# One ring of ten weight buffers for an expert layer, and its last steps in another order

## The chip, the cores and the metric

The kernel runs on one core of a Trainium2 chip. The metric is the device time of one execution in microseconds. Three runs of the kernel before took 1271.21, 1271.64 and 1274.15 us; the median is 1271.64.

## What is computed

One decoder layer in float32, for 256 prompt tokens (16 meta tokens ahead of them) and 8 sampled tokens. The first part is attention and pooling; the change leaves it as it is. The second part is a layer of 32 experts, of which each token takes its best four, and a final norm. Cut to what matters:

```python
logits = t @ w_router + b_router
top_v, top_i = lax.top_k(logits, 4)
gates = softmax(top_v)
# for each expert e and the tokens that chose it:
gu = xb @ w_gate_up[e] + b_gate_up[e]          # 1024 -> 2048
gate = minimum(gu[:, :1024], 7.0)
up = clip(gu[:, 1024:], -7.0, 7.0)
act = gate * sigmoid(gate * 1.702)
ye = ((up + 1.0) * act) @ w_down[e] + b_down[e] # 1024 -> 1024
y = sum over the four experts of gate_weight * ye
x = x + y
y_prompt, y_sample = rmsnorm(x, final_norm_g)
```

Each expert's w_gate_up is 8 MiB and its w_down 4 MiB, in float32, and every expert is read.

## The kernel before

Five engines each have their own program; semaphores order them. SP (SyncE) issues nearly all loads, ACT (ScalarE) and DVE (VectorE) take products out of PSUM, PE (TensorE) multiplies. All data lie in one SBUF tensor, `arena`; PSUM is `ps`, eight banks of 512 columns. A float32 product stands in the trace as two MATMUL records.

The expert part runs over 16 pairs of experts. A pair (`pair`, L911 on PE, L1191 on ACT, L1586 on DVE) has 64 rows for each of its two experts, of which 8 are the sampled tokens. Its weights come in twelve chunks of 2 MiB, 128 partitions x 4096: chunks 0 to 7 are w_gate_up, 8 to 11 w_down; an even chunk belongs to the first expert of the pair, an odd one to the second. PE uses them two at a time. For c = 0 to 3 it multiplies the gathered tokens `xg` with chunks 2c and 2c + 1 (L949; 16 products, 32 records in the trace); behind c = 0 come the products that add b_gate_up (L960). It then gathers the tokens of the next pair (L907). ACT and DVE make the hidden rows (L1601 to L1612, L1207), PE turns them round (L971), and two groups of down products follow (L1000, chunks 8 and 9, then 10 and 11). `pickT` spreads the result over the tokens (L1012 the first 512 columns, L1016 the other 512), and DVE adds it to x (L1628). DVE also adds the sampled rows of the pair, weighted, into `y_sample` (L1623): 72 rows in which the two experts' sampled rows still stand apart.

The chunks go through six slots of 16 KiB a partition (`slot`), chunk c into slot c modulo 6. SP waits for `slot_free` of the slot, which PE counts up with the last product on it. In the first pair three spare buffers take chunks 6, 7 and 8, so these have no slot; the next pair's chunks 0 to 2 follow ahead of chunks 9 to 11. The slots overlap buffers of the first part of the kernel: slots 0 to 3 hold the gate weights of the mixers, 4 and 5 w_out. So the first loads wait for those: L379 for the mixers, L381 and L382 for projection and stores, L388 for w_out, L390 for the router (`top_ready`). SP's queue is in order.

In the last pair the products with b_down, weighted by the gates (`gatesT`), come between the two down groups (L983) and start the sums in PSUM. Behind the last pair DVE, ACT, SP and PE read `most`, the largest number of tokens of one expert, and go through all pairs again if it is over 56; with these inputs it is not. Then PE adds up the sampled rows (L1036, `fold64` sums the two experts' rows) with their b_down (L1037), DVE copies them out (L1673), the squares and means of three tiles of x are taken (L1238, L1243 on ACT, L1651 on DVE), ACT takes roots (L1246), and DVE scales each tile (L1665). SP stores three pieces (L408, L410).

Of the kernel before, what the change touches and what calls it, by code (L numbers as in the profile page):

```python
# [14 lines left out]
ALU = mybir.AluOpType  # L15
# [36 lines left out]
NSLOT = 6  # L52
# [18 lines left out]
def build(nc, a, o):  # L71
    with ExitStack() as ctx:
# [16 lines left out]

        ring0 = take(NSLOT * SLOT)  # L90
        slot = [at(ring0 + SLOT * c, SLOT) for c in range(NSLOT)]
# [14 lines left out]
        assert cache0 + NBUF * PAGES * (C + R) + NB * C <= ring0 + NSLOT * SLOT  # L106
# [4 lines left out]
        w_p = slot[5].rearrange("p (k n) -> p k n", k=KD)  # L111
# [3 lines left out]
        start = take(NT * D)  # L115
        xn = at(start, NT * D).rearrange("p (t d) -> p t d", t=NT)
        x_in = xn
        vals = xn
        h2 = xn
# [7 lines left out]
        mT = at(start, KD * TQ).rearrange("p (k t) -> p k t", k=KD)  # L127
        start = take(CT * H * NO)
        norm2_start = start
# [6 lines left out]
        w_pool = at(take(G * 256), G * 256).rearrange("p (g n) -> p g n", g=G)  # L136
        start = take(3 * T)
        r_bc = at(start, 2 * T).rearrange("p (k t) -> p k t", k=2)
# [4 lines left out]
        ones = at(take(P), P)  # L143
        vrow = at(take(P), P)[0:VECS, :]
        vecT = at(take(VECS), VECS)
        small = at(take(64), 64)
# [8 lines left out]
        overlay = top[0]  # L155
# [39 lines left out]
        y_short = r_bc.rearrange("p k t -> p (k t)")[:, 0:512]  # L195

        top_front = top[0]
        top[0] = overlay
        lg = at(take(NT * NE), NT * NE).rearrange("p (t e) -> p t e", t=NT)
        top8 = at(take(NT * 8), NT * 8).rearrange("p (t e) -> p t e", t=NT)  # L200
        rt = at(hT0 + 3 * D, 4 * NT * NE).rearrange("p (n t e) -> p n t e", n=4, t=NT)
        sel = at(take(NT * NE), NT * NE).rearrange("p (t e) -> p t e", t=NT)
        rank = at(take(QT * NE), QT * NE).rearrange("p (t e) -> p t e", t=QT)
        gates = at(take(NT * NE), NT * NE).rearrange("p (t e) -> p t e", t=NT)
        most = at(take(2), 2)
        most_i = at(take(2), 2).bitcast(I32)
        pick = at(take(QT * P), QT * P).rearrange("p (t u s) -> p t u s", t=QT, u=2)
        pickg = at(take(QT * P), QT * P).rearrange("p (t u s) -> p t u s", t=QT, u=2)
        pickT = at(hT0 + 4 * D, QT * P).rearrange("p (t n) -> p t n", t=QT)
        sample_gate = at(take(NP), NP)  # L210
# [96 lines left out]
        def _(sp):  # L307
# [59 lines left out]
            def load_slots(p, n, chunks):  # L367

                for c in chunks:
                    s = c % NSLOT  # L370
                    sp.wait_ge(slot_free[s], 2 * n + 1 + c // NSLOT)
                    load(p, c, slot[s], in_chunk[s])
# [1369 lines left out]
```

## Time and profile before

| | us |
|---|---|
| median of the runs | 1271.64 |
| the profiled execution | 1275.13 |
| its span | 1273.3 |
| PE busy in it | 1159.5 |
| DVE busy | 329.1 |
| ACT busy | 157.6 |

The profile is of one execution. Its span runs from its first instruction to its last; its own time is 1.8 us more than that. The page cuts the span into 40 slices of 31.8 us and gives for each the busy share of each engine, the clock that TensorE was granted and what the DMA engines moved. The timeline lists instructions in order of time: start, length, engine, line of the kernel, operation, what it writes and reads, count; in brackets the idle time of the engine before it and what ended it. PEld is the weight load of PE, which runs beside it.

### The profile page before, as it was taken

To read this page: it belongs to the slowest core of one execution; us is meant where nothing else is said; L and a number is where in the kernel's file an instruction comes from. 1 tells how busy PE (TensorE), PEld (TensorE's weight loads), DVE (VectorE), ACT (ScalarE), POOL (GpSimd) and SP (SyncE) were. 2 spreads that over 40 slices of the span, in tenths; PEclk is the share of its full clock that TensorE was granted. 3 is DMA by queue.
4 is the path that set the end of the run, shared out by engine and by line. 5 is a ranking of instruction groups with operands and counts; after the bars stand their busy time and mean duration, and the time that the engine had idled before them with its cause. 6 is when DMAs were issued, how large, how long until landed. Compare 5 with 4: busy or idle time off the path is not lost. (4 is left out here: it accounts for less than half of the span.)

```text
span 1273.3 us, 14579 instructions
## 1 busy us (share of the span) xinstructions
PE 1159.5 (91%) x5969; PEld 549.8 (43%) x5969; DVE 329.1 (26%) x576; ACT 157.6 (12%) x309; POOL 39.4 (3%) x62
## 2 busy tenths in 40 slices
PE   5999999999999988989898989889898989898976
PEld 3767767755444333434243433334333434333321
DVE  2244446544032121212031221212121302112123
ACT  2224322212110000101010100000010101000001
POOL 3051100000000000000000000000000000000000
PEclk9999999999999999999999999999999999999988
DMA  9366470466689999999999999999999999999990
GB/s 325 98 211 238 151 229 35 184 237 243 261 346 404 429 429 428 429 428 428 428 429 429 429 428 429 428 428 428 428 429 428 428 428 428 428 428 428 428 384 36
DMA packets 46794, 448.64 MB, mean 352 GB/s; under 512 B 4514, under 2 KB 14286, under 8 KB 21029
## 3 DMA queue, kind: packets, MB, share of 16 engines
q1 hardware_dynamic: 44645, 428.75, 80.8%
q0 software_dynamic: 1792, 18.88, 3.9%
q10 hardware_dynamic: 328, 0.60, 0.2%
q8 instruction: 21, 0.34, 0.1%
q14 instruction: 8, 0.07, 0.0%
HBM read 446.76 MB, written 1.68 MB: 352 GB/s over the span
## 5 line engine op out<-in xcount | busy, mean ns | idle before, releaser
L949 PE MATMUL ps<-arena 128*64 128x512 f32 x2048 | 470.3, 613 | 68.2 <-DMA arena<-in_w_gate_up 61.0
L949 PEld LDWEIGHTS ps<-arena 128*64 128x64 f32 x2048 | 164.0, 141 | 362.2 <-issue 352.5
L1000 PE MATMUL ps<-arena 128*64 128x512 f32 x1024 | 227.8, 598 | 10.0 <-DMA arena<-in_w_down 5.2
L1044 ACT ACTIVATE arena<-ps 128x512 f32<-128x512 f32 (+11 forms) x177 | 94.7, 555 | 401.1 <-PE ps L1000 219.3
L1601 DVE TENSOR_SCALAR arena<-ps 128x512 f32<-128x512 f32 x32 | 22.1, 692 | 470.8 <-PE ps L949 470.8
L1000 PEld LDWEIGHTS ps<-arena 128*64 128x64 f32 x1024 | 77.6, 137 | 149.7 <-issue 149.2
L1207 ACT ACTIVATE arena<-arena 128x512 f32<-128x512 f32 x32 | 20.2, 630 | 546.8 <-DVE arena L1601 546.8
L1623 DVE SCALAR_TENSOR_TENSOR arena<-arena 72x1024 f32<-72x1024 f32 x16 | 20.5, 1280 | 243.4 <-ACT arena L1044 243.4
L907 PEld LDWEIGHTS ps<-arena 128*128 128x128 f32 x512 | 58.4, 192 | 13.1 <-issue 12.2
L907 PE MATMUL ps<-arena 128*128 128x128 f32 x512 | 61.4, 278 | 0.1
L790 PE MATMUL ps<-arena 128*128 128x264 f32 x256 | 59.6, 387 | 0.0
L790 PEld LDWEIGHTS ps<-arena 128*128 128x128 f32 x256 | 47.6, 190 | 8.2 <-issue 0.6
L1628 DVE TENSOR_TENSOR arena<-arena,ps 128x1024 f32<-128x1024 f32 x32 | 37.6, 1217 | 11.8 <-PE ps L1016 11.8
L1612 DVE TENSOR_TENSOR arena<-arena 128x512 f32<-128x512 f32 x32 | 34.1, 1067 | 1.1
L629 PE MATMUL ps<-arena 128*128 128x128 f32 x256 | 32.6, 275 | 0.6 <-issue 0.6
L1012 PE MATMUL ps<-arena 128*128 128x512 f32 x64 | 31.7, 618 | 0.0
L1016 PE MATMUL ps<-arena 128*128 128x512 f32 x64 | 30.1, 592 | 0.0
L629 PEld LDWEIGHTS ps<-arena 128*128 128x128 f32 x256 | 27.9, 140 | 5.0 <-issue 4.9
L773 PE MATMUL ps<-arena 128*128 128x512 f32 x64 | 28.4, 597 | 0.0
L1476 DVE RECIPROCAL arena<-arena 128x528 f32<-128x528 f32 x8 | 27.6, 3455 | 0.3
L1363 DVE COPY arena<-ps 128x512 f32<-128x512 f32 x32 | 21.5, 688 | 20.6 <-PE ps L629 20.4
L1606 DVE SCALAR_TENSOR_TENSOR arena<-arena 128x512 f32<-128x512 f32 x32 | 22.1, 692 | 1.2
(281 smaller groups left out, 679.3 us busy)
## 6 DMA issues: line engine op xcount, KB each, us to landing
arena<-in_w_gate_up SPq DMA_DIRECT2D x128, 2048.0 KB, 17.1
arena<-in_w_down SPq DMA_DIRECT2D x64, 2048.0 KB, 17.2
arena<-in_w_in SPq DMA_DIRECT2D x8, 1024.0 KB, 9.5
arena<-in_w_out SPq DMA_DIRECT2D x2, 2048.0 KB, 11.7
arena<-in_w_in SPq DMA_DIRECT2D x2, 1088.0 KB, 11.9
arena<-in_w_in SPq DMA_DIRECT2D x1, 2048.0 KB, 22.8
arena<-in_x_prompt SPq DMA_DIRECT2D x3, 512.0 KB
arena<-in_consts SPq DMA_DIRECT2D x1, 1046.5 KB, 7.8
```

Of the source, the lines that this page charges most:

```text
L629: m = nc.tensor.transpose(ps[:, 3 * (s % 2) + k, P * i:P * i + P], key[:, P * k:P * k + P], ident)
L773: m = mm(ps[:, bank, :], mT[:, k, P * t:P * t + P], w_out[n][:, k, :], start=(k == 0), stop=(k == KD - 1))
L790: m = mm(ps[:, 4 + u, 0:TM], w[:, kk, u, P * (h % 2):P * (h % 2) + P], hT[:, kk, META:T], start=(kk == 0), stop=(kk == KD - 1))
L907: m = mm(ps[:, 6 + k // 4, P * (k % 4):P * (k % 4) + P], h2[:, t, P * k:P * k + P], pick[:, t, :, :].rearrange("p u s -> p (u s)"), start= ...
L949: m = mm(ps[SL * e:SL * e + SL, b, :], xg[:, 2 * c + kk, SL * e:SL * e + SL], w[e][:, kk, b, :], start=(c == 0 and kk == 0), stop=(c == 3 ...
L1000: m = mm(ps[SL * e:SL * e + SL, u, :], hidT[:, 4 * c + kk, SL * e:SL * e + SL], w[e][:, kk, u, :], start=(c == 0 and kk == 0), stop=(c == ...
L1012: mm(ps[:, 2 + 2 * t, :], pickT[:, t, :], ye[:, 0:512], start=not last, stop=True, skip_group_check=last)
L1016: m = mm(ps[:, 3 + 2 * t, :], pickT[:, t, :], ye[:, 512:D], start=not last, stop=True, skip_group_check=last)
L1044: return act.activation(out, in_, ACT.Copy)
L1476: link(dve.reciprocal(sig[:, :, :], sig[:, :, :]))
L1612: dve.tensor_tensor(hid[:, at_u].rearrange("p (k q) -> p q k", k=4), *natural, ALU.mult).then_inc(hid_ready, 1)
L1628: dve.tensor_tensor(x[:, t, :], x[:, t, :], ps[:, 2 + 2 * t:4 + 2 * t, :].rearrange("p b n -> p (b n)"), ALU.add).then_inc(y_added, 1)
```

## The change

Memory is laid out anew so that ten slots of 2 MiB find room: slots 0 to 3 and 7, 8 are the old six (`low`), slots 4 to 6 lie over the buffers of the attention part, slot 9 over small buffers that are free after the router. The spare buffers go. Chunk i of the whole run (12 for each pair, in order) goes into slot i modulo 10; one semaphore, `chunk_free`, counts the chunks that PE is done with, and SP waits for the count (`refill`). Since 12 chunks meet 10 slots in the same way only every five pairs, SP and PE write five pairs out in a loop of two passes, and five more behind it. final_norm_g is loaded at the end, into slot 2, and its load no longer stands among the first chunks.

The b_down products of the prompt tokens move from the last pair to the first. In the last pair PE adds up the sampled rows of the pairs before it, and their b_down, into banks 6 and 7 behind the first group, does two products that nobody reads (`keep_warm`) behind each of the next two groups, and adds the last pair's own sampled rows behind L1016 with a matrix `own_gate` that holds the weights. DVE adds the result to x by halves of 512 columns, and ACT squares each half when it is there. The final scaling reads the sampled rows from PSUM. ACT and DVE read `most` ahead of the last pair. ACT does one root of a spare value within the last pair.

```diff
-NSLOT = 6
+NSLOT = 10
+NLOW = 6
+        slot = low[0:4] + [at(spare0 + SLOT * j, SLOT) for j in range(3)] + low[4:6] + [at(late0, SLOT)]
...
@@ SP @@
+            def refill(p, r, rounds):
+                for c in range(12):
+                    i = 12 * r + c
+                    if i >= NSLOT:
+                        sp.wait_ge(chunk_free, rounds * 60 + i - NSLOT + 2 - i % 2)
+                        load(p, c, slot[i % NSLOT], in_chunk[i % NSLOT])
-            load_slots(0, 0, range(4))
+            for c in range(4):
+                sp.wait_ge(gab_done, c + 1)
+                load(0, c, slot[c], in_chunk[c])
             sp.wait_ge(pe_wo, 2)
...
-            load(0, 6, spare[0], in_wo[0])
-            sp.dma_start(final_g, a["final_norm_g"].rearrange("(a n) -> a n", a=1).to_broadcast([P, D])
-                         ).then_inc(in_final, 16)
-            load_slots(0, 0, range(4, 6))
-            load(0, 8, spare[2], in_p)
+            for c in range(4, 7):
+                load(0, c, slot[c], in_chunk[c])
+            for n in range(2):
+                sp.wait_ge(wo_done, n + 1)
+                load(0, 7 + n, slot[7 + n], in_chunk[7 + n])
             sp.wait_ge(top_ready, 1)
-            load(0, 7, spare[1], in_wo[1])
-            for c in range(3):
-                sp.wait_ge(slot_free[c], 2)
-                load(1, c, slot[c], in_chunk[c])
-            load_slots(0, 0, range(9, 12))
-            load_slots(1, 1, range(3, 2 * NSLOT))
-            with sp.Fori(2, NP) as p:
-                pair_weights(p, p)
+            load(0, 9, slot[9], in_chunk[9])
+            refill(0, 0, 0)
+            with sp.Fori(0, 2) as g:
+                for r in range(1, 6):
+                    refill(g * 5 + r, r, g)
+            for r in range(1, 6):
+                refill(10 + r, r, 2)
+            sp.wait_ge(chunk_free, 12 * (NP - 1) + 4)
+            sp.dma_start(final_g, a["final_norm_g"].rearrange("(a n) -> a n", a=1).to_broadcast([P, D])
+                         ).then_inc(in_final, 16)
...
 PE, in pair:
                     if c == 0:
...
+                        if last:
+                            pe.wait_ge(sample_added, NP)
+                            pe.wait_ge(pickT_ready, n + 1)
+                            pe.wait_ge(y_added, 2 * n + 2)
+                            for u in range(2):
+                                half = slice(512 * u, 512 * u + 512)
+                                mm(ps[0:NB, 6 + u, :], const["fold64"][0:y_rows, 0:NB], y_sample[:, half],
+                                   start=True, stop=False, skip_group_check=True)
+                                mm(ps[0:NB, 6 + u, :], gatesT[:, 2, 0:NB], b_down[:, half], start=False, stop=False,
+                                   skip_group_check=True)
+                    if last and c in (1, 2):
+                        keep_warm(2, 5)
...
-                    if last and c == 1:
-                        pe.wait_ge(in_b_down, 16)
+                    if first and c == 1:
+                        pe.wait_ge(in_bias, 80)
+                        pe.wait_ge(gate_kept, 3)
...
+                    if last:
+                        m.then_inc(comb_half, 1)
...
+                if last:
+                    for u in range(2):
+                        m = mm(ps[0:NB, 6 + u, :], own_gate[0:y_rows, :], ye[0:y_rows, 512 * u:512 * u + 512],
+                               start=False, stop=True, skip_group_check=True)
+                    m.then_inc(pe_wo, 1)
...
@@ ACT @@
+                if last:
+                    act.activation(small[:, 48:49], small[:, 49:50], ACT.Sqrt)
...
+            def first_halves(half):
+                for t in range(QT):
+                    if half is not None:
+                        act.wait_ge(half, t + 1)
+                    act.activation(sgm[:, 512 * t:512 * t + 512], x[:, t, 0:512], ACT.Square, accum_out=small[:, t:t + 1]
+                                   ).then_inc(sumsq, 1)
+            first_halves(x_half)
             with act.If(count > CAP):
...
+                if t < QT:
+                    act.wait_ge(y_added, 2 * NP + 1 + t)
+                    act.activation(h2[:, t, 512:D], x[:, t, 512:D], ACT.Square, accum_out=small[:, 50 + t:51 + t]
+                                   ).then_inc(act_step, 1)
+                    act.wait_ge(meansq, 7)
+                else:
+                    act.wait_ge(pe_wo, 7)
+                    act.activation(x[0:n, t, :], ps[0:n, 6:8, :].rearrange("p b n -> p (b n)"), ACT.Square,
+                                   accum_out=small[0:n, 50 + t:51 + t]).then_inc(act_step, 1)
+                act.wait_ge(act_step, t + 1)
+                act.activation(small[0:n, 8 + t:9 + t], small[0:n, 50 + t:51 + t], ACT.Sqrt,
+                               bias=small[0:n, 4 + t:5 + t], scale=1.0 / D).then_inc(root, 1)
...
@@ DVE @@
+                if last:
+                    for t in range(QT):
+                        dve.wait_ge(comb_half, t + 1)
+                        dve.tensor_tensor(x[:, t, 0:512], x[:, t, 0:512], ps[:, 2 + 2 * t, :], ALU.add
+                                          ).then_inc(x_half, 1)
+                    for t in range(QT):
+                        dve.wait_ge(pe_comb, 2 * n + t + 2)
+                        dve.tensor_tensor(x[:, t, 512:D], x[:, t, 512:D], ps[:, 3 + 2 * t, :], ALU.add
+                                          ).then_inc(y_added, 1)
+                    return
```

On SP, the first loads of the weights stand like this before, from the one ahead of final_norm_g on (128x4096 is one chunk; what a row waits for stands in its brackets):

```order
L365 DMA arena<-in_w_gate_up 128x4096
L386 DMA arena<-in_final_norm_g 128x1024
L365 DMA arena<-in_w_gate_up 128x4096 [waits slot_free4]
L365 DMA arena<-in_w_gate_up 128x4096 [waits slot_free5]
L365 DMA arena<-in_w_down 128x4096
L365 DMA arena<-in_w_gate_up 128x4096 [waits top_ready]
L365 DMA arena<-in_w_gate_up 128x4096 [waits slot_free0]
...
L365 DMA arena<-in_w_gate_up 128x4096 [waits slot_free2]
L365 DMA arena<-in_w_down 128x4096 [waits slot_free3]
L365 DMA arena<-in_w_down 128x4096 [waits slot_free4]
L365 DMA arena<-in_w_down 128x4096 [waits slot_free5]
L365 DMA arena<-in_w_gate_up 128x4096 [waits slot_free3]
```

and now:

```order
L373 DMA arena<-in_w_gate_up 128x4096 x3
L373 DMA arena<-in_w_gate_up 128x4096 [waits wo_done]
L373 DMA arena<-in_w_down 128x4096 [waits wo_done]
L373 DMA arena<-in_w_down 128x4096 [waits top_ready]
L373 DMA arena<-in_w_down 128x4096 [waits chunk_free] x2
```

The load of final_norm_g has left, the two rows that wait for w_out's buffers have become loads of chunks 7 and 8, and chunks 10 and 11 of the first pair come ahead of all of the second.

On PE, the last pair stands like this before, from its first weight group on (64x512 is a product with a chunk, in_chunk its slot):

```order
L949 MATMUL ps<-arena 64x512 x15
L960 MATMUL ps<-arena 128x512 x3
L949 MATMUL ps<-arena 64x512 [waits in_chunk3,in_chunk2]
L949 MATMUL ps<-arena 64x512 [waits in_chunk5,in_chunk4]
L949 MATMUL ps<-arena 64x512 [waits in_chunk1,in_chunk0]
...
L1000 MATMUL ps<-arena 64x512 [waits in_chunk3,in_chunk2,hidT_act]
L983 MATMUL ps<-arena 128x512 [waits hid_ready,in_b_down,hidT_dve]
L983 MATMUL ps<-arena 128x512 x3
L1000 MATMUL ps<-arena 64x512 [waits in_chunk5,in_chunk4]
```

and now:

```order
L965 MATMUL ps<-arena 64x512 x15
L976 MATMUL ps<-arena 128x512 x3
L984 MATMUL ps<-arena 8x512 [waits y_added,pickT_ready,sample_added]
L986 MATMUL ps<-arena 8x512
L984 MATMUL ps<-arena 8x512
L986 MATMUL ps<-arena 8x512
L965 MATMUL ps<-arena 64x512 x15
L858 MATMUL ps<-arena 128x512 x2
L965 MATMUL ps<-arena 64x512 x15
L858 MATMUL ps<-arena 128x512 x2
...
L1018 MATMUL ps<-arena 64x512 [waits in_chunk1,in_chunk0,hidT_dve]
```

The four products with b_down have left the place ahead of the second down group, and four products for the sampled rows and two times two others stand among the first three groups.

On ACT, the end of the program stands like this before, behind the branch to the further passes:

```order
L1238 ACTIVATE arena<-arena 128x1024 [waits y_final]
L1246 ACT_TABLE_LOAD
L1246 ACTIVATE arena<-arena 128x1 [waits meansq] x2
L1243 ACTIVATE arena<-arena 8x1024 [waits y_final]
L1246 ACTIVATE arena<-arena 8x1 [waits meansq]
```

and now, from the last pair's turn of the hidden rows on:

```order
L1234 ACT_TABLE_LOAD
L1234 ACTIVATE arena<-arena 128x1
L1064 ACTIVATE arena<-ps 128x512 [waits pe_down]
L1064 ACTIVATE arena<-ps 128x512 [waits chunk_free]
L1259 ACTIVATE arena<-arena 128x512 [waits x_half] x2
L1263 COMPARE_AND_BRANCH
...
L1275 ACT_TABLE_LOAD
L1275 ACTIVATE arena<-arena 128x512 [waits y_added]
L1283 ACT_TABLE_LOAD [waits act_step]
L1283 ACTIVATE arena<-arena 128x1 [waits meansq]
L1280 ACTIVATE arena<-ps 8x1024 [waits pe_wo]
```

A table load and a root stand in the pair, two squares ahead of the branch, and two table loads behind it, one ahead of a square and one ahead of a root.

## Rows read from the trace of the kernel before

**Rows 1.** The page's head, and what the DMA engines moved in 40 slices.

```profile
span 1273.3 us, 14579 instructions
...
GB/s 325 98 211 238 151 229 35 184 237 243 261 346 404 429 429 428 429 428 428 428 429 429 429 428 429 428 428 428 428 429 428 428 428 428 428 428 428 428 384 36
```

**Rows 2.** The page's instruction queue, and its issues: size of each, us to landing.

```profile
q8 instruction: 21, 0.34, 0.1%
...
arena<-in_w_gate_up SPq DMA_DIRECT2D x128, 2048.0 KB, 17.1
arena<-in_w_down SPq DMA_DIRECT2D x64, 2048.0 KB, 17.2
```

**Rows 3.** Windows: stretch, length, busy time of five engines, granted clock, DMA share, GB/s.

```profile
325.00:334.00 9.00, 9.00 (x48) 3.11 (x47) 0.85 (x2) 2.51 (x5) 0.00 (x0) 1.00 0.10 24
334.00:360.00 26.00, 25.75 (x140) 11.35 (x138) 6.90 (x10) 2.47 (x4) 0.00 (x0) 1.00 0.99 420
360.00:392.00 32.00, 31.50 (x144) 11.01 (x142) 4.40 (x5) 1.77 (x4) 0.00 (x0) 1.00 0.80 320
1200.00:1238.30 38.30, 30.12 (x130) 10.84 (x130) 6.74 (x9) 1.86 (x3) 0.00 (x0) 0.91 0.99 423
```

**Rows 4.** Timeline of SP's queue: the issues of the first weights.

```profile
239.32 27.67 SPq L365 DMA_DIRECT2D arena<-in_w_gate_up  x4
...
280.92 0.42 SPq L365 DMA_DIRECT2D arena<-in_w_gate_up  x1
...
296.79 9.20 SPq L365 DMA_DIRECT2D arena<-in_w_gate_up  x2
306.03 0.43 SPq L365 DMA_DIRECT2D arena<-in_w_down  x1
314.35 26.81 SPq L365 DMA_DIRECT2D arena<-in_w_gate_up  x4
...
366.60 19.02 SPq L365 DMA_DIRECT2D arena<-in_w_gate_up  x5
```

**Rows 5.** Timeline of PE in the first three pairs.

```profile
325.64 7.09 PE L949 MATMUL ps<-arena 128*64 128x512 f32 x32
...
333.73 20.82 PE L949 MATMUL ps<-arena 128*64 128x512 f32 x96
...
359.44 13.96 PE L1000 MATMUL ps<-arena 128*64 128x512 f32 x64 [0.25 <-ACT arena L1044]
...
377.74 7.09 PE L949 MATMUL ps<-arena 128*64 128x512 f32 x32 [0.49 <-DVE arena L1628]
...
447.80 2.76 PE L949 MATMUL ps<-arena 128*64 128x512 f32 x11 [2.71 <-DMA arena<-in_w_gate_up]
```

**Rows 6.** Timeline of PE in the last pair.

```profile
1211.28 7.09 PE L949 MATMUL ps<-arena 128*64 128x512 f32 x32 [2.70 <-DMA arena<-in_w_gate_up]
1221.07 8.53 PE L949 MATMUL ps<-arena 128*64 128x512 f32 x32 [2.69 <-DMA arena<-in_w_gate_up]
...
1242.17 3.70 PE L983 MATMUL ps<-arena 32*128 32x512 f32 x8
1245.80 7.09 PE L1000 MATMUL ps<-arena 128*64 128x512 f32 x32
```

**Rows 7.** Timeline of DVE and ACT behind the last pair.

```profile
1255.76 2.35 DVE L1628 TENSOR_TENSOR arena<-arena,ps 128x1024 f32<-128x1024 f32 x2 [0.81 <-PE ps L1016]
1259.75 0.06 DVE L1650 MEMSET arena<- 128x1 f32 x1 [1.63 <-issue]
...
1261.01 1.28 ACT L1246 ACT_TABLE_LOAD   x1
...
1266.87 1.05 ACT L1243 ACTIVATE arena<-arena 8x1024 f32<-8x1024 f32 x1 [4.28 <-DVE arena L1673]
...
1269.59 0.14 DVE L1664 RECIPROCAL arena<-arena 8x1 f32<-8x1 f32 x1
1269.77 1.27 DVE L1665 SCALAR_TENSOR_TENSOR arena<-arena 8x1024 f32<-8x1024 f32 x1
```

More of the change, by code:

```diff
@@ L87, in take @@
             return start
-        ring0 = take(NSLOT * SLOT)
-        slot = [at(ring0 + SLOT * c, SLOT) for c in range(NSLOT)]
+        ring0 = take(NLOW * SLOT)
+        low = [at(ring0 + SLOT * c, SLOT) for c in range(NLOW)]
         w_uk = at(ring0, H * C)[0:NO, :].rearrange("p (h c) -> p h c", h=H)
@@ L222, in build @@
         hid, ye = gate, up
-        final_g = at(norm2_start + SLOT + KD * P, D)
-        spare = [at(take(SLOT), SLOT), at(norm2_start, SLOT), at(take(SLOT), SLOT)]
-        assert norm2_start + SLOT + KD * P + D <= con0 + sum(n for _, n in FRONT)
-        top[0] = max(top[0], top_front)
+        final_g = slot[2][:, 0:D]
         ident = const["ident"]
@@ L762, in score_head @@
                 mm(ps[:, 1, K0:K0 + LP], qT[:, h, P:2 * P], k[:, 0:LP], start=True, stop=True).then_inc(pe_s, 1)
[L764 removed]
+            w_out = [low[4 + n].rearrange("p (k n) -> p k n", k=KD) for n in range(2)]
             def project(t, n, bank):
@@ L909, in gather, with uses, ring, chunk @@
                 m.then_inc(pe_gather, 1)
-            def pair(n, extra, ahead, first=False, last=False):
+            def uses(s):
+                return 12 * NP // NSLOT + (s < 12 * NP % NSLOT)
+            def ring(r, rounds):
+                def chunk(c):
+                    i = 12 * r + c
+                    s = i % NSLOT
+                    pe.wait_ge(in_chunk[s], rounds * 96 + 16 * (i // NSLOT + 1))
+                    return slot[s]
+                return chunk
+            def extra_ring(m):
+                def chunk(c):
+                    s = EXTRA[c % 6]
+                    pe.wait_ge(in_chunk[s], m * 32 + 16 * (uses(s) + c // 6 + 1))
+                    return slot[s]
+                return chunk
+            def pair(n, chunk, extra, ahead, first=False, last=False):
                 if extra:
@@ L1189, in take_gathered, with pair @@
                      ).then_inc(xg_ready, 1)
-            def pair(n, extra, ahead, first=False):
+            def pair(n, extra, ahead, first=False, last=False):
                 if extra:
@@ L1584, in choose, with pair @@
                                   ALU.mult).then_inc(pickg_ready, 1)
-            def pair(p, n, extra, first, ahead):
+            def pair(p, n, extra, first, ahead, last=False):
                 if ahead:
```

232 lines of the change are left out of this document (100 added, 132 removed).

## The prediction

> **What bounds the kernel now.** I read the slices of the page first: from 400 us to the last slice but one the DMA engines move 428 or 429 GB/s, flat, while the rate before that is ragged [rows 1]. What flows there is the expert weights, 128 + 64 loads of 2048 KB [rows 2]: 192 chunks of 2.097 MB, 4.89 us each at 429 GB/s, 58.7 us for the twelve chunks of a pair of experts. Then the PE timeline of the first pairs: while PE waits for nothing, a pair takes 52.1 us (325.64 to 377.74), and in pair 2 it waits for weights for the first time, 2.71 us before 447.80 [rows 5]. So from about 400 us on the weight stream sets the pace and PE has 6.6 us to spare in each pair. A faster PE there is worth nothing. Time can come from two places alone: bytes that the stream did not move before 400 us, and what lies behind the last byte. The window that ends at 1238.30 still runs at 423 GB/s [rows 3]; the span ends at 1273.3 [rows 1]. So 35.0 us lie behind the last weight.
>
> The windows before 400 us show the holes. From 325 to 334 us the stream moves 24 GB/s, from 334 to 360 us 420, from 360 to 392 us 320 [rows 3]. Nothing else holds it up: the loads wait for buffers. In the list of issues, nine chunks go out before PE's first weight group at 325.64 (four from 239.32, one at 280.92, two from 296.79, one at 306.03, the first of the four from 314.35) [rows 4]; that is six ring slots and three spare buffers. Later a row of five begins only at 366.60 [rows 4]: the fourth chunk of pair 1 waits for slot 3, which holds a w_down chunk of pair 0 until the first half of the down product is over.
>
> **The change part by part.** *One ring of ten.* Ten chunks now land before the restart, and final_g no longer goes among them. The tenth waits for top_ready, as the ninth did, and has from 314.35 to the restart for its 4.89 us. The hole from 325 to 334 stays, since both kernels wait there for PE's first group; the stream restarts at about 334.0, some 1.4 us after that group ends (325.64 + 7.0). One chunk ahead: -4.9 us.
>
> The second hole goes if every slot is freed before the stream asks for it. From 334.0 two chunks take 9.78 us, so it asks for the next pair of slots at 343.8, 353.6, 363.3, 373.1, 382.9, 392.7, 402.5. PE frees them in the same order, from [rows 5]: groups of 7.0 us end at 340.7, 347.7 and 354.5; the first down group at 366.4; the second at 373.4, and now 3.6 us later, at 377.0, as the b_down products stand before it (eight records of 0.45 us, 1242.17 to 1245.80 [rows 6]); pair 1 begins at 377.74 + 3.6 = 381.3 and its first two groups end at 388.4 and 396.5. All are early, by 3.1 us at least (340.7 against 343.8), against the 1.4 us that an issue takes. So the hole of (429 - 320) x 32 us / 429 = 8.1 us closes. The 9 GB/s that lack from 334 to 360 I leave as start-up. That gives **-13.0 us** for the last weight. PE is then behind the stream until about pair 6 (it starts pair 1 27.7 us after its weights landed at 353.6, and gains 6.6 us a pair), inside the 49 us that ten slots hold. The b_down products in pair 0 are hidden by that backlog; without it they would cost 3.6 us. final_g, queued after the last weight, adds 0.5 MB there, 1.2 us, and is first read some 15 us later: nothing.
>
> *Unrolled loops.* The ring repeats after five pairs, so SP and PE have five pairs written out in a loop of two passes and five more behind it. More code is fetched. The profile's instruction queue moved 0.34 MB in 21 packets, 16 KB each, for the whole program before [rows 2]; the 14 passes of PE's loop can hardly all have been fetched anew within 21 packets. Between 0 (fetched beside the stream) and 3 us (three times those bytes more, 1.0 MB at 429 GB/s, and some margin), I take **+1.0 us**, nearer the low end, as no wait of PE in the rows is without a weight or an engine behind it.
>
> *b_down out of the last pair.* It stood between the two down groups, 1242.17 to 1245.80, after the last byte had landed (1238.3) [rows 3, 6]. PE runs on there without a wait: **-3.6 us**.
>
> *Sampled rows on TensorE.* In the last pair eight records of 512 columns (3.6 us) come after the first group, and four records of keep-warm work (1.8 us) after each of the next two. They wait for the sample sums of pair 14, long done, and for pickT; behind them in PE's queue stand the weight groups. Before, PE waited 2.70 and 2.69 us for the third and fourth group, and the fourth took 8.53 us where the third took 7.09 [rows 6]. The second ended at 1208.5 (1211.28 less the wait). Now the second ends at 1208.5 + 3.6 = 1212.1, the third at 1213.9 + 7.0 = 1220.9, the fourth at 1222.7 + 7.0 = 1229.7, against 1229.6 before: **0**, if the fourth runs at the speed of the third; +1.5 us if it stays slow.
>
> *The end.* Call E the end of the last weight group (1252.9 before, [rows 6]). Before, the first add on DVE starts at E + 2.9; two adds take 2.35; 1.63 us of idle "issue" follow (the count is read and the branch taken); then the sample sums on PE, their copy, and three scalings, the last from 1269.77 for 1.27 [rows 7]. The span ends 2.3 us after that, with the store: E + 20.4. Now: the half rows' adds start at about E + 1.1 and E + 2.0 (four records earlier), 0.6 to 0.7 us each, and each is squared on ACT (0.75 with its read, between half of and all of the 1.05 that 1024 columns take [rows 7]): ACT is free at E + 3.4. The second halves are added by E + 4.3, beside this. The early dummy root is meant to bring the table in ahead, but behind ACT's branch the new program has two more table loads, one ahead of the second squares and one ahead of the first root; each is 1.28 us [rows 7]. So: branch 0.5 (a third of that 1.63, as the read is gone), load 1.28, square 0.75, load 1.28, root 0.3 (an estimate, two of the small instructions of 0.14), and the first scale factor is there at E + 7.5. Then reciprocal and scaling, 0.14 + 1.28, three times: E + 11.8 (ACT's other squares and roots, done by E + 10.1, run beside). Store 2.3: E + 14.1. The reading of the count has moved ahead of the pair, where DVE and ACT idle. 14.1 - 20.4 = **-6.3 us**, between -3.5 (squares and branch at the high price, the sample square late) and -8.9 (both table loads hidden).
>
> Sum: -13.0 + 1.0 - 3.6 + 0 - 6.3 = -21.9 us. The profiled execution's 1275.13 becomes 1253.2, its span 1251.4. It lies 3.5 us above the median of the runs, which I keep apart: 1271.64 - 21.9 = **1249.7 us**.
>
> **The rivals.**
> *The second hole stays* (chance 0.10). If a slot is asked for before PE has freed it, the 8.1 us remain and one chunk is all that the ring gives: 1257.8. For it: the margin is 3.1 - 1.4 = 1.7 us at one place. Against: the others are wider, and a miss there costs only the difference.
> *The last pair comes late* (0.10): the sample sums and keep-warm records hold PE beyond the landing of the fourth group and it stays at 8.53 us, and the branch costs more: +1.5 and +2.5, 1253.7.
> *The table is in place* (0.07): the change does what the dummy root is for, or the loads fall into waits: 2 x 1.28 us less, 1247.1.
> *Slower* (0.04): code fetch stalls PE. A piece of code that has to come through a queue full of weights could take as long as they do, 17.1 us from issue to landing [rows 2]; one such wait in each of 14 pairs, less the 6.6 us to spare, is 14 x 10.5 = 147 us: 1397. It decides from 6.6 us a pair, and makes the kernel slower than before from 6.6 + 21.9 / 14 = 8.2 us. For it: five times as much code in the loop. Against: pair 0 and pair 15 of the kernel before were straight-line code too, run beside a full stream, and every PE wait in their rows has a weight or an engine as its cause [rows 5, 6].
>
> **How the numbers follow.** The forecast's chance is 0.69, with its own range from 1244.5 (fetch at 0 and the end at -8.9 give 1246.1, the start-up and the scatter of runs the rest) to 1255 (fetch at 3, the end at -3.5). The range 1244.5 to 1257 takes in the late last pair and the table's case and leaves out most of the second hole and the slow case. A measurement of this kernel can tell 0.3%, 3.8 us, from no change. Faster by more: 0.95; within: 0.01; slower: 0.04.
>
> **What would show it.** The last weight should land near 1226 us instead of 1238.3, with 429 GB/s from 334 us on and no window near 320. PE's first wait for weights should come about pair 6, not pair 2. In the last pair the fourth group should take 7.1 us, and nothing should stand between the two down groups. After E, two table loads of 1.28 us on ACT should stand before the first root, and the span should end 14 us after E. A window under 420 GB/s after 340 us, PE idle with "issue" as its cause inside pairs, or E to end over 17 us would make the prediction wrong at that term.

## The result and the profile after

| us | before | changed |
|---|---|---|
| median of the runs | 1272.89 (1271.21 to 1274.37, 4 runs) | 1257.72 (1256.33 to 1259.48, 4 runs) |
| the profiled execution | 1275.13 | 1256.33 |
| its span | 1273.3 | 1254.4 |

The ratio is 0.9886, with a 95% interval of 0.987 to 0.9903. The kernel is faster by 15.2 us, and the forecast was 21.9. The time lies 0.7 us above the range and 8.0 above the forecast of 1249.7: 6.7 by the gain, and 1.25 because the kernel before has a median of 1272.89 with its fourth run, where the forecast set out from 1271.64. In later runs, side by side on another chip, the same two kernels gave 1271.77 and 1255.91 us, ratio 0.9873 (0.9857 to 0.9889): 15.9 us.

The page after, its head, slices and instruction queue, against [rows 1, 2]:

```profile
span 1254.4 us, 14478 instructions
...
GB/s 322 107 197 235 177 197 71 136 234 335 210 429 426 429 427 427 427 428 428 427 426 426 428 428 428 428 427 426 428 428 428 427 427 429 428 427 426 429 427 126
...
q8 instruction: 49, 0.80, 0.3%
```

The stream is full from the twelfth slice on, two earlier than before, and 28 more packets of code were fetched. The windows (columns as in [rows 3]):

```profile
325.00:334.00 9.00, 9.00 (x48) 3.18 (x48) 0.85 (x2) 2.51 (x5) 0.00 (x0) 1.00 0.11 20
334.00:360.00 26.00, 25.75 (x139) 11.26 (x137) 6.89 (x10) 2.39 (x4) 0.00 (x0) 1.00 0.98 411
360.00:392.00 32.00, 31.51 (x126) 11.02 (x124) 4.39 (x5) 1.85 (x4) 0.00 (x0) 0.95 1.01 429
1200.00:1226.00 26.00, 23.38 (x102) 7.77 (x98) 6.06 (x8) 3.34 (x5) 0.00 (x0) 1.00 1.01 428
1226.00:1230.00 4.00, 4.00 (x20) 1.35 (x20) 0.69 (x1) 0.00 (x0) 0.00 (x0) 1.00 0.60 252
1230.00:1234.00 4.00, 3.50 (x18) 1.09 (x16) 0.00 (x0) 0.00 (x0) 0.00 (x0) 1.00 0.36 145
```

The hole of 360 to 392 is closed, as forecast. The end is new: at 1226, when the weights should have been there, the DMA share falls to 0.60 and then to 0.36, and the bytes go on to 1234. Some engines are done and others are not. In the trace each chunk counts its semaphore up 16 times. I read each count as one DMA engine's share of the chunk, which the experiments below bear out; the first and the last of the 16 counts of the last chunk are in the table further down. PE in the last pair, against [rows 6]:

```profile
1215.16 7.09 PE L965 MATMUL ps<-arena 128*64 128x512 f32 x32
...
1226.11 7.09 PE L1018 MATMUL ps<-arena 128*64 128x512 f32 x32
1233.70 7.09 PE L1018 MATMUL ps<-arena 128*64 128x512 f32 x32 [0.50 <-DMA arena<-in_w_down]
1240.71 1.98 PE L1030 MATMUL ps<-arena 128*128 128x512 f32 x4
```

The fourth group takes 7.09, nothing stands between the down groups, and the second of them waits for the last weight: the stream reaches to within 7.1 us of E = 1240.7. (E, the end of the last weight group, is read here and below from the start of the product behind it.) ACT and DVE behind E, against [rows 7]:

```profile
1244.20 1.28 ACT L1275 ACT_TABLE_LOAD   x1
1245.49 0.63 ACT L1275 ACTIVATE arena<-arena 128x512 f32<-128x512 f32 x1
...
1246.29 1.28 ACT L1283 ACT_TABLE_LOAD   x1
1247.58 0.29 ACT L1283 ACTIVATE arena<-arena 128x1 f32<-128x1 f32 x1
```

```profile
1248.18 1.28 DVE L1720 SCALAR_TENSOR_TENSOR arena<-arena 128x1024 f32<-128x1024 f32 x1
...
1250.95 1.27 DVE L1720 SCALAR_TENSOR_TENSOR arena<-ps,arena 8x1024 f32<-8x1024 f32 x1
```

Both table loads stand before the first root, as forecast, and the span ends 13.7 us after E.

### The profile page after: what moved, and what is told of

It is laid out like the page before. It is cut to its first block, busy times and chain, and to the rows that moved or that the text cites. A ratio compares the mean times of both kernels' runs of the same rounds, so it can differ in the third digit from the quotient of the medians.

```text
span 1254.4 us, 14478 instructions
## 1 busy us (share of the span) xinstructions
PE 1157.9 (92%) x5981; PEld 545.7 (43%) x5981; DVE 325.8 (26%) x573; ACT 162.3 (13%) x318; POOL 39.5 (3%) x62
## 4 chain that ended last, share of the span: by engine, by line
PE 56%; DMA 38%; ACT 2%; DVE 2%; issue 1%; SPq 1%; DVEq 0%; ACTq 0%
DMA arena<-in_w_gate_up 28%; PE ps L965 16%; PE ps L1018 11%; DMA arena<-in_w_down 10%; PE ps L802 5%; PE ps L919 4%; PE ps L641 2%; PE ps L785 2%; PE ps L522 1%; PE ps L659 1%; ACT arena L1064 1%; PE ps L568 1%; PE ps L682 1%; PE ps L1030 1%; PE ps L618 1%
## 5 line engine op out<-in xcount | busy, mean ns | idle before, releaser
L965 PEld LDWEIGHTS ps<-arena 128*64 128x64 f32 x2048 | 158.8, 139 | 343.7 <-issue 337.7
L1018 PEld LDWEIGHTS ps<-arena 128*64 128x64 f32 x1024 | 77.3, 137 | 150.0 <-issue 143.7
L802 PE MATMUL ps<-arena 128*128 128x264 f32 x256 | 59.6, 387 | 0.0
```

What stands on the lines that cost most here:

```text
L802: m = mm(ps[:, 4 + u, 0:TM], w[:, kk, u, P * (h % 2):P * (h % 2) + P], hT[:, kk, META:T], start=(kk == 0), stop=(kk == KD - 1))
L965: m = mm(ps[SL * e:SL * e + SL, b, :], xg[:, 2 * c + kk, SL * e:SL * e + SL], w[e][:, kk, b, :], start=(c == 0 and kk == 0), stop=(c == 3 ...
L1018: m = mm(ps[SL * e:SL * e + SL, u, :], hidT[:, 4 * c + kk, SL * e:SL * e + SL], w[e][:, kk, u, :], start=(c == 0 and kk == 0), stop=(c == ...
```

## The experiments

The last chunk, engine by engine, and the times, of all runs. "Code" is the packets of the instruction queue in the whole program; "first engine" and "last engine" are the first and the last of the 16 counts of the last chunk, and "spread" is the time between them. These and E are of the one profiled execution, whose own time stands beside the median of the runs: in ring9, root_behind_branch and bias_last the two are 3 us and more apart. The ratio is to the kernel before on the same chip.

| run | code | first engine | last engine | spread | E | profiled us | median us | ratio |
|---|---|---|---|---|---|---|---|---|
| before | 21 | 1238.23 | 1240.48 | 2.2 | 1252.8 | 1275.13 | 1272.89 | |
| changed | 49 | 1225.58 | 1233.56 | 8.0 | 1240.7 | 1256.33 | 1257.72 | 0.9886 |
| old_ring_written_out | 47 | 1239.77 | 1245.08 | 5.3 | 1256.0 | 1277.95 | 1277.35 | 1.0037 |
| ring9 | 29 | 1229.81 | 1233.51 | 3.7 | 1244.2 | 1259.66 | 1256.48 | 0.9873 |
| ring9_bias_late | 29 | 1225.55 | 1229.57 | 4.0 | 1238.3 | 1253.82 | 1253.93 | 0.9849 |
| ring9_bias_late_root | 29 | 1225.67 | 1229.70 | 4.0 | 1238.6 | 1252.90 | 1254.29 | 0.9857 |
| root_behind_branch | 49 | 1227.32 | 1236.03 | 8.7 | 1243.5 | 1257.93 | 1254.92 | 0.9850 |
| bias_last | 49 | 1225.00 | 1233.20 | 8.2 | 1243.2 | 1258.71 | 1262.30 | 0.9904 |
| no_warm | 49 | 1224.44 | 1232.29 | 7.9 | 1239.4 | 1254.98 | 1257.69 | 0.9870 |
| ring9_late_root_no_warm | 29 | 1225.90 | 1229.66 | 3.8 | 1238.1 | 1252.48 | 1251.92 | 0.9826 |
| ring9_written_out | 47 | 1227.13 | 1234.79 | 7.7 | 1241.9 | 1256.28 | 1255.76 | 0.9872 |
| bias_late10 | 49 | 1227.62 | 1235.84 | 8.2 | 1243.7 | 1259.25 | 1257.44 | 0.9880 |
| changed_kernel_again | 49 | 1225.15 | 1233.04 | 7.9 | 1240.2 | 1255.71 | 1255.91 | 0.9873 |
| kernel_before_again | 21 | 1237.50 | 1239.34 | 1.8 | 1248.5 | 1271.53 | 1273.80 | 1.0009 |

**Who makes the engines drift apart?** In the changed kernel the spread grows all the way: 1.9 us at 403, 4.8 near 760, 8.0 at 1225. In the kernel before it stays at 2.25 from 430 us to the end. The theory "code": each 16 KB packet of code holds up one DMA engine, and a chunk that is spread over sixteen engines lands with the one that lost most. The rivals: "depth" (ten slots allow a drift that six forbid) and "bytes" (the prediction's 1 us, all engines alike).

The kernel before, with nothing changed but the 14 middle pairs of PE written out:

```diff
-            with pe.Fori(1, NP - 1) as p:
-                pair(p, False, True)
+            for p in range(1, NP - 1):
+                pair(p, False, True)
```

> The kernel before, with its six slots, and PE's 14 middle pairs written out one after the other instead of a loop; nothing else. Theory code: each 16 KB packet of code takes one of the 16 DMA engines out of the weight stream for 1 to 2 us, and since every chunk is striped over all 16, the chunk lands with the engine that has lost most. Then the instruction queue moves about 49 packets instead of 21, the sixteen landings of a chunk spread from 2.3 us at 430 us to about 8 at the end, and the time is 5 to 6 us above before (1277 to 1279). Theory depth: the engines drift apart because ten slots let them run ahead; here there are six, so the spread stays at 2.3 us and the time is that of before within 1 us. Theory bytes (the prediction's): 0.46 MB more in the stream, 1 us more.

Measured: ratio 1.0037 (1.0025 to 1.0049), 1277.35 us. The page's queue, and PE in the last pair:

```profile
q8 instruction: 47, 0.77, 0.2%
```

```profile
1236.61 7.09 PE L1000 MATMUL ps<-arena 128*64 128x512 f32 x32
1243.63 3.69 PE L983 MATMUL ps<-arena 32*128 32x512 f32 x8
1247.25 8.79 PE L1000 MATMUL ps<-arena 128*64 128x512 f32 x32
```

The drift is there with six slots: 2.1 at 509 us, 4.8 at 900, 6.35 at 1097, 5.3 at the end. So depth isn't needed for it. The last landing is 4.6 us later than in the first profile of before, and 0.37% is the price of the written-out code by itself: 4.7 us in the means, 3.2 in the medians. That is less than the 5 to 6 us expected, and the spread ends below the expected 8. Bytes (0.43 MB more, 1 us) fall: 0.08% lies outside the interval.

The other way round: a ring of ten for the first chunks and of nine after that, which repeats after three pairs, so that PE's loop body is three pairs instead of five; and the same with b_down's products in pair 13.

```diff
-            with pe.Fori(0, 2) as g:
-                for r in range(1, 6):
-                    pair(g * 5 + r, ring(r, g), False, True)
-            for r in range(1, 6):
-                pair(10 + r, ring(r, 2), False, r < 5, last=r == 5)
+            with pe.Fori(0, 4) as g:
+                for r in range(1, BODY + 1):
+                    pair(g * BODY + r, ring(r, g), False, True)
+            for r in range(1, BODY + 1):
+                pair(4 * BODY + r, ring(r, 4), False, r < BODY, last=r == BODY, bias=r == 1)
```

(BODY is 3, and `bias=r == 1` is in the second kernel alone.)

> The changed kernel with chunks 0 to 9 in ten slots and everything behind in a ring of nine, which repeats after three pairs: SP and PE loop four times over three pairs and have three more written out. Theory code: if three pairs stay in PE's buffer, the queue moves some 33 packets, the spread at the end is about 3 us, and the last chunk lands some 5 us earlier for that and 4 us later because chunk 19 on waits for b_down's products in the first pair: 1 to 3 us faster than the changed kernel, 15 to 18 below before. Theory depth: nine slots are nearly ten, spread 7 to 8 us, so with the later slots 3 to 5 us slower than the changed kernel, 9 to 12 below before.

> As the run with nine slots, and the b_down products of the prompt rows in pair 13 instead of the first. Theory code: slots are free in time again, so the last chunk lands near 1228 us of the span instead of 1233.6, and PE finds 6.6 us to spare in pair 13, so the products cost nothing there: 5 to 6 us faster than the changed kernel, 19 to 21 below before. Theory depth: spread 7 to 8 us at the end and the time of the changed kernel within 1 us.

In both the code packets are 29, and the spread is 3.7 and 4.0 instead of 8.0. In ring9_bias_late the trace has no code packet between 520 and 1077 us: the body of three pairs is fetched once and held, where that of five came again. The first engine is done at 1225.55, as in the changed kernel, and the last one 4.0 us earlier. E moves by 2.4 alone, since PE is now the later one: last landing to E takes 8.7 us instead of 7.15. The ratio, 0.9849 (0.983 to 0.9868), is below both of the changed kernel's, though its interval meets that of the second. In ring9's profiled execution, which took 3.2 us more than the median of its runs, the whole stream is late instead. Windows from 345 and 360 us of ring9, then its b_down products and the group behind them in the first pair, then the windows of ring9_bias_late:

```profile
345.00:360.00 15.00, 14.75 (x88) 7.68 (x86) 6.88 (x10) 2.67 (x4) 0.00 (x0) 1.00 0.96 393
360.00:392.00 32.00, 31.51 (x118) 10.65 (x116) 4.39 (x5) 1.58 (x3) 0.00 (x0) 0.89 0.92 385
```

```profile
365.37 4.18 PE L1016 MATMUL ps<-arena 32*128 32x512 f32 x8
369.49 9.95 PE L1023 MATMUL ps<-arena 128*64 128x512 f32 x32
```

```profile
345.00:360.00 15.00, 14.75 (x88) 7.67 (x86) 6.89 (x10) 2.67 (x4) 0.00 (x0) 1.00 0.98 403
360.00:392.00 32.00, 31.50 (x143) 11.03 (x140) 4.40 (x5) 1.58 (x3) 0.00 (x0) 1.00 1.01 427
```

With one slot less, the first pair with b_down's products frees the slots too late: (427 - 385) x 32 / 427 = 3.1 us and 0.4 us before it, of the 3.9 us by which the last landing differs. The products are not all of it: in this execution the granted clock was 0.89 in the stretch, and the group behind them took 9.95 us, where the changed kernel's took 8.78. How much the shorter executions of ring9 lose there isn't shown. With ten slots the same move:

```diff
-                pair(10 + r, ring(r, 2), False, r < 5, last=r == 5)
+                pair(10 + r, ring(r, 2), False, r < 5, last=r == 5, bias=r == 1)
```

> The changed kernel with b_down's products in the pair numbered 11 instead of the first one. Theory 'hidden either way' (the prediction's): with ten slots the first pair's 3.7 us and its slower group are covered by the weights that are already there, the stream runs at 429 GB/s from 334 us on in both, and the time stays at 1257.7. Rival 'as in the ring of nine', where the same move gained 3.9 us at the last landing: the first pair holds up the stream here too, and the last landing comes 1 us or more earlier, 1256.5 or less.

1257.44 us, 0.988 (0.9863 to 0.9897), against 0.9873 for the changed kernel on the same chip: no difference. (The stream began some 2.5 us late in its profile; from 360 to 392 it ran at 428 GB/s.) With ten slots the first pair hides b_down, as the prediction had it.

The dose: the ring of nine is kept and its twelve looped pairs are written out, in the kernel ring9_late_root_no_warm, which comes below under "A better version". Nothing else differs, so this is the cleanest pair:

```diff
-            with pe.Fori(0, 4) as g:
+            for g in range(4):
```

> Run ring9_late_root_no_warm with TensorE's twelve looped pairs written out; the ring of nine, SyncE's loop, the order of loads and all else stay. Theory 'code': about 20 more code packets of 16 KB, one DMA engine held 1.07 us by each; the first engine is done with the last chunk where it was (1225.9), the last one 3 to 5 us later (1229.7 becomes 1233 to 1235, spread 3.8 becomes 7 to 9), E 1241 instead of 1238, the time 1255 to 1256 instead of 1251.9. Theory 'depth' (ten slots let the engines drift apart): the ring is still nine deep, so the spread stays at 3.8 and the time at 1252. Theory 'bytes' (0.33 MB more at 429 GB/s): all sixteen engines 0.8 us later, spread unchanged, 1252.7.

Code 29 to 47, spread 3.8 to 7.7, time 1251.92 to 1255.76, the ratios' intervals apart (0.9813 to 0.9839, 0.9855 to 0.989). Code is confirmed once more, in size as well; of the 5.1 us at the last landing 1.2 belong to a later start of the stream in that execution.

**How a packet of 16 KB costs so much.** Between 430 and 1220 us the changed kernel fetches 29 code packets; each takes 1.07 us (median), where a weight packet of the same size takes 0.61. The 16 counts of each chunk show where the time goes. From 432 us to the end all sixteen move on by 4.89 us from one chunk to the next, each to within 0.2 us, but for 32 chunks. In each of these a single count falls back, and the other fifteen keep their places. It falls back by 1.4 to 1.7 us 30 times, each within a chunk of one of the 30 code packets that come before the last landing, and by 0.7 and 0.8 us twice, beside two 8 KB packets of another instruction queue (at 514 and 1186 us). It is the same with fewer packets: in ring9_bias_late 10 large steps and a small one for 10 code packets and one of 8 KB, and in both profiles of the kernel before one step for one packet. Seven of the sixteen counts never fall back and are within 0.8 us of each other at the last chunk; the other nine take all the steps and are 2.7 to 8.0 us behind the first.

So, with a count read as an engine, a packet sets back one engine, and in this kernel what that engine lost stays lost. The lateness of all sixteen added up grows from 12.6 us at 398 to 59.6 at 1225: 47 us. Shared evenly that would be 2.9 us an engine; unevenly it is 8 on the worst. The trace does not name the engine of a packet, so why it was always one of these nine is open.

**b_down back between the down groups** of the last pair:

```diff
-                pair(10 + r, ring(r, 2), False, r < 5, last=r == 5)
+                pair(10 + r, ring(r, 2), False, r < 5, last=r == 5, bias=r == 5)
```

> The changed kernel with b_down's eight products back between the down groups of the last pair, where the kernel before had them; the ring, the loops and the rest of the end stay. The last weight lands as in the changed kernel, slowest engine at 1233.6. Theory 'on the path': the first down group ends at 1233.2, the eight products take 3.69 and end at 1236.9, the group behind them runs at 8.79, E is 1245.7, that is 4.9 later, and the time 1262.6. The prediction's own term (3.6, the group behind not slower) gives 1244.4 and 1261.3. Rival 'hidden': the last chunk's late engines cover the products, E 1240.8 to 1242.5.

```profile
1225.52 7.09 PE L1018 MATMUL ps<-arena 128*64 128x512 f32 x32
1232.54 3.70 PE L1011 MATMUL ps<-arena 32*128 32x512 f32 x8
1236.17 7.09 PE L1018 MATMUL ps<-arena 128*64 128x512 f32 x32
```

E moves 2.5 us against the changed kernel, and 2.8 counted from the last landing (10.0 for 7.15): neither 4.9 nor 3.6, since the second group runs at 7.09 and the last weight lands 0.66 us after the products have begun. The times are higher by more, 1262.30 us; two of the six are near 1258.7, the profile's among them, and four near 1262.4. What the four have in addition isn't shown. On the path the products are: 0.9904 (0.9889 to 0.9918), against 0.987 (0.9855 to 0.9885) for the next kernel on the same chip.

**The products that nobody reads,** taken out:

```diff
-                    if last and c in (1, 2):
-                        keep_warm(2, 5)
```

> The changed kernel without the two calls between the gate-up groups of its last pair whose four products each (1.99 us a call) are thrown away. TensorE waits 0.5 us for the last chunk in the changed kernel, so it has no use for the 4 us: E stays at 1240.7 and the time at 1257.6 if the clock holds without them (last down group 7.09). Rival 'the clock needs them': the granted clock falls ahead of or in the down groups, the last group takes 8.5 as the fourth group of the kernel before did, E 1242.1, the time 1259.

```profile
1212.89 7.09 PE L965 MATMUL ps<-arena 128*64 128x512 f32 x32 [2.69 <-DMA arena<-in_w_gate_up]
...
1232.43 7.09 PE L1016 MATMUL ps<-arena 128*64 128x512 f32 x32 [1.52 <-DMA arena<-in_w_down]
```

1257.69 us, no difference. In the profiled execution PE waits 2.69 us ahead of the fourth group and the groups still take 7.09. It is the shortest of five (1254.98 to 1258.99), and whether the longer ones lose clock there isn't shown. Nor do the products always hold the clock where they are in: in the profiles of bias_late10, ring9 and root_behind_branch, which have them, the two down groups take 15.65 us instead of 14.2:

```profile
1228.12 15.65 PE L1018 MATMUL ps<-arena 128*64 128x512 f32 x64
```

That row is of bias_late10. The fall comes in some executions and not in others.

**The end.** The dummy root moved behind ACT's branch, first on the ring of nine, then alone:

```diff
-                if last:
-                    act.activation(small[:, 48:49], small[:, 49:50], ACT.Sqrt)
...
+            act.activation(small[:, 48:49], small[:, 49:50], ACT.Sqrt)
```

> As the run before it, and the dummy root on ACT stands behind the branch instead of in the last pair. One table load instead of two between the last weight group and the first root: 1.28 us off the end if those loads are on the path, so 1.0 to 1.4 us faster than the run before it; no difference if DVE or PE sets the end there.

> The changed kernel with one move: the dummy root that brings the root's table to ScalarE goes from before the branch to behind it, so that both ways into the end carry the same table. Theory 'two loads': behind E the changed kernel has two loads of 1.28 us on ScalarE, one for the squares and one for the root, and one of them falls away: E stays at 1240.8, from E to the end of the span 13.6 becomes 12.3, the time 1256.4. Rival 'cover': the loads lie beside TensorE's last products, which end 5.4 us behind E, and nothing moves (13.6, 1257.7).

```profile
1247.01 1.28 ACT L1269 ACT_TABLE_LOAD   x1
1248.30 0.20 ACT L1269 ACTIVATE arena<-arena 128x1 f32<-128x1 f32 x1
```

One load of 1.28 us stands there instead of two (the rows are of root_behind_branch), and from E to the end of the span it is 12.5 and 12.6 us instead of 13.7: the load was on the path. In the medians it can't be told: 1254.29 against 1253.93 on one ring, 1254.92 against 1255.91 and 1257.72 on the other. E of root_behind_branch, 1243.5, is of the longest of its four runs (1257.93); the other three took 1254.8 to 1254.9.

**A better version.** The ring of nine with b_down late, the root behind the branch and no `keep_warm`:

> Run ring9_bias_late_root without the two calls whose products are thrown away. There the last chunk's slowest engine was done at 1229.70, and the last down group began only at 1231.5, since TensorE came late to the first one (1223.57). Theory 'TensorE is the later one': 4 us less on TensorE and it waits for the last chunk again, E is 1229.7 + 7.1 = 1236.8 instead of 1238.57, the time 1252.4 if the run's 1254.3 is kept as the base. Rival 'clock': without the calls the granted clock is lower in the down groups, each takes 8.5 or more, E 1238.3, and the time stays at 1254.

1251.92 us (1251.45 to 1252.48), 0.9826 (0.9813 to 0.9839): 22 us under the kernel before. The profile shows little of what is gained against ring9_bias_late_root: the two profiled executions are 0.4 us apart, the medians 2.4, on two chips. Windows of it:

```profile
1200.00:1212.00 12.00, 10.95 (x54) 3.73 (x52) 0.00 (x0) 0.00 (x0) 0.00 (x0) 1.00 1.01 431
1212.00:1226.00 14.00, 11.41 (x46) 4.32 (x44) 6.75 (x9) 1.86 (x3) 0.00 (x0) 0.78 1.00 425
```

In these windows of the last pair PE waits for weights (1.05 us) and for DVE (0.79 and 1.80), the granted clock then falls, to 0.78 in the mean of 1212 to 1226, between its levels of 1.2 and 2.4 GHz, and the two down groups take 16.5 us instead of 15.1. They begin 2.0 us earlier, so E moves only 0.5. A fall of the clock costs there what the rival named, but that the missing products brought it isn't shown: the profile of no_warm has a longer wait ahead of the fourth group, 2.69 us, and no fall. Which part of the 2.4 us belongs to PE stays open.

**The two kernels once more.**

> The changed kernel itself, beside the two others on one chip, so that its time and the landing of its last chunk are known from a second profile: 1257.7 by its first four times, spread of the last chunk 8.0 and last landing 1233.6 by its first profile.

> The kernel before itself, for a second profile: its first profiled execution took 1275.13 us, 3.5 above the median of its runs, and the prediction's terms were read from it. Theory 'the profile was of a long execution': a second one near 1271 to 1272 lacks 1.5 to 3.5 us somewhere, in the last pair by the length of its groups (8.53 and 8.78 us become 7.09) or at the start by the first weight group (325.64 comes earlier); then the terms were too large by that much for the median. Rival 'the same everywhere': the second profile has the first weight group at 325.6, the last landing at 1240.5 and both slow groups again, and the 3.5 us lie outside of what the trace divides.

The profiled execution of before took 1271.53 us this time. PE in its last pair, against [rows 6]:

```profile
1219.93 7.09 PE L949 MATMUL ps<-arena 128*64 128x512 f32 x32 [2.72 <-DMA arena<-in_w_gate_up]
...
1230.86 7.09 PE L1000 MATMUL ps<-arena 128*64 128x512 f32 x32
1237.88 3.69 PE L983 MATMUL ps<-arena 32*128 32x512 f32 x8
1241.50 7.09 PE L1000 MATMUL ps<-arena 128*64 128x512 f32 x32
```

The fourth group and the first down group, 8.53 and 8.78 us in the profile from which the prediction was made, take 7.09 each: 3.1 us. The first weight group starts at 324.83 instead of 325.64, and the restart of the stream with it; the fourth group gets its weights 1.1 us earlier. So E comes 4.3 us earlier, and as the end behind it is 0.6 longer, that is the 3.7 us between the two spans.

## Why the prediction was wrong

Two executions of like kind, the second profiles of both kernels, divide the gain: spans 1269.6 and 1253.9, 15.7 us. Each is at the short end of its kernel's runs.

| term | forecast | measured | from |
|---|---|---|---|
| the stream, first engine done | -13.0 | -12.4 | 1237.50 to 1225.15 |
| code fetch, the last engine's lag | +1.0 | +6.1 | spread 1.84 to 7.89 |
| last landing to E | -3.6 | -2.0 | 9.18 to 7.15 |
| E to the end of the span | -6.3 | -7.4 | 21.1 to 13.7 |
| sum | -21.9 | -15.7 | |

The first profiles of both kernels (spans 1273.3 and 1254.4, 18.9 us) give -12.6, +5.7, -5.2 and -6.8 by the same division: the term for code is the one far off either way.

*One ring of ten: right.* One chunk ahead and the second hole closed, 429 GB/s from 360 us on (from 334 to 360 it was 411, where the forecast had 429). The rival that the hole stays is out; that its 1257.8 us lie 0.1 from the measured 1257.72 is chance. PE's first wait for weights came in pair 4 (2.22 us before 563.53), not pair 6.

*Unrolled loops: the step that failed.* The prediction priced the code at +1.0 us, by its bytes at the stream's mean rate, and bounded it by 3 us; measured, it is +6.1. The packets were as many as it reckoned (0.46 MB more, 0.45 expected). But their cost does not spread over the stream: each sets back one engine by 1.5 us, the worst lags by 8 us, and a chunk is there only when its last sixteenth is. Five of the 6.2 us that are missing go to this one term, and the range was too narrow for the same reason. The prediction took the low end because no PE wait in its rows was one for code. After the change there is one such wait at most, at the turn of the loop, with code packets at 654 and 660 us beside it, and it cost nothing that the last pair shows:

```profile
656.52 0.41 PE L950 MATMUL ps<-arena 128*128 128x128 f32 x2 [3.60 <-issue]
```

So the rival "slower" had the wrong victim: it let code wait behind weights, and it was weights that waited behind code. The Trainium skill, page "Runtime: NRT & Kernel Launch", section on instruction fetch mechanics, says that a taken branch to a target outside of the current window of two pages forces a fetch, and that kernels prefer full unrolling where possible. The 3.60 us agree with a fetch at the turn of the loop. A window of two pages doesn't agree: ring9_bias_late takes six packets from 392 to 520 us, in its first turn of three pairs, and then turns three more times with no packet. Full unrolling does not pay in this kernel: written out, the old ring is 0.37% slower, and the ring of nine 3.8 us. That a loop which fits is held was the prediction's own inference; it came true for three pairs, and five pairs came again, as estimated.

*b_down out of the last pair: right in kind, too large.* In the first profile of before two groups had run slowly, so the products began 1.7 us after the last landing (1242.17 against 1240.48) and all of it was on the path; there last landing to E did fall by 5.2 us, 3.6 for the products and the rest because PE came late. In the other execution they began 1.5 us before it. The term was read from an execution that the prediction itself had put 3.5 us above the median of three runs, and the 21.9 us were then taken off the median all the same.

*Sampled rows and keep-warm: right,* 0: the fourth group took 7.09 and PE still waited 0.50 us for the last weight, so their PE time lies in waits for weights. The rival of a late last pair did not come.

*The end: right,* a little better than forecast. Both table loads came, so the rival of a table in place is out; the first scaling starts 7.5 us behind E and the span ends at 13.7, where 14.1 was forecast.

## What to carry to other kernels

Beside a full weight stream, look at the size of a loop's body before writing it out: a body that the engine holds brings no packets, one that it doesn't hold brings packets that set back single DMA engines, and the price is read at the last engine's landing, not from the bytes. For a transfer that all engines share, the time between its first and last count is a row worth looking at before any mean rate. And where a profiled execution isn't at the median, find out which groups ran slowly in it before a term is read from there.

## What was not expected of the hardware

A code packet of 16 KB took 1.07 us, a weight packet of the same size 0.61, and each code packet set one of a chunk's sixteen counts back by 1.4 to 1.7 us, for good. At the end of the changed kernel's stream nine counts were 2.7 to 8.0 us behind the first, and seven within 0.8. A body of three pairs was held by PE and one of five was not. And the granted clock in the last pair differs between executions of one kernel: the same group took 8.78 us in one profile of before and 7.09 in the other; behind the eight 32-row products of b_down it took 8.78 in the first pair of the changed kernel, and 7.09 in the last pair of bias_last.
